# Output projection of a hybrid encoder layer: one fp32 product against three fp32r terms with split operands

### What is the reference?

```python
def token_mix(...):
    ...
    return (g_a * y_a + g_b * y_b) @ w_o          # 512x1024 @ 1024x1024, float32

def reference(...):
    ...
        mix = token_mix(u1, ...)
        x = layer_norm(alpha * x + (1.0 + gt1) * mix, ln1_w[l], ln1_b[l])
        u2 = layer_norm(x) * (1.0 + sc2) + sh2
        ffn = moe_ffn(u2, ...)      # router, 64 experts of width 256, top 8, and one shared expert
        x = layer_norm(alpha * x + (1.0 + gt2) * ffn, ln2_w[l], ln2_b[l])
    return x
```

### What was edited?

`w_o` now lands in a ring of three chunks. ScalarE copies each chunk of the activations and each chunk of `w_o` to fp32r (`y_hi`, `wo_hi`), VectorE subtracts these from the originals (`y_lo`, `wo_lo`), and TensorE does three fp32r products for each one before. A chunk of `w_o` from the fourth on is asked for once the chunk three before it has been split, and x and the rows stand behind the chunks in the same queue. The buffers of the split are given back before `u2T`, `shw` and `hs` are allocated, so the shared expert's weights are asked for only when the projection has ended and the third token tile is out.

```diff
--- before.py
+++ after.py
@@ -1649,6 +1649,7 @@
 GRP, GCOLS = 3, 4
 FIRST_OWN, OWN = 7, 4
 ON_PE = 5
+WO_RAW = 3
 
 
 def row_of(vec):
@@ -1661,10 +1662,8 @@
 
     with ExitStack() as ctx:
         s = Scope(nc, ctx, "mix")
-        wo = s.sb("wo", [P, KC, D])
         rows = s.sb("rows", [P, 5, D])
         xs = s.sb("x", [P, TT, D])
-        u2T = s.sb("u2T", [P, KC, T])
         tmp = s.sb("tmp", [P, D])
         u2n = s.sb("u2n", [P, 2, D])
         st = s.sb("st", [P, 2, 6])
@@ -1672,9 +1671,7 @@
         rstd = s.sb("rstd", [P, 2 * TT])
         rw = s.sb("rw", [P, KC, E])
         rb = s.sb("rb", [P, E])
-        shw = s.sb("shw", [P, KC, 2, F_EXP])
         hT = g["u1T"][:, 0:2]
-        hs = s.sb("hs", [P, 2, T])
         sc = s.sb("sc", [P, TT, E])
         sel = s.sb("sel", [P, TT, E])
         m8 = s.sb("m8", [P, TT, GROUPS, 8])
@@ -1691,13 +1688,22 @@
         iob = s.sb("iob", [E, E])
         cnt = s.sb("cnt", [E, 3])
         rk = s.sb("rk", [P, TT, E])
-        rest = s.sb("rest", [P, TT, E])
+        rest = er
         place = s.sb("place", [P, P])
         cols = s.sb("cols", [P, TT, GRP * GCOLS])
         nb = s.sb("nb", [E, 1])
         nbr = s.sb("nbr", [E, P])
         M = s.sb("M", [E, OVER])
         ci = s.sb("ci", [E, 1])
+        with ExitStack() as until_mixed:
+            def part(name, shape, dt=F32):
+                return until_mixed.enter_context(nc.sbuf_tensor(f"mix_{name}", shape, dt))
+            wo = part("wo", [P, WO_RAW, D])
+            wo_hi, wo_lo = (part(n, [P, KC, D], F32R) for n in ("wo_hi", "wo_lo"))
+            y_hi, y_lo = (part(n, [P, KC, T], F32R) for n in ("y_hi", "y_lo"))
+        u2T = s.sb("u2T", [P, KC, T])
+        shw = s.sb("shw", [P, KC, 2, F_EXP])
+        hs = s.sb("hs", [P, 2, T])
         bank = [s.ps(f"bank{i}") for i in range(8)]
         (u2_normed, scaled, x_in, rows_in, sh_in, mixed, mix_read, var1, std1, u2_ready, tp_done, tp_read, u2_out, cols_set,
          rt_in, h_done, gate_read, up_read, shd_in, sh_silu, logit, score, sel_done, dve, consts, a_ready,
@@ -1706,24 +1712,28 @@
          rt_in h_done gate_read up_read shd_in sh_silu logit score sel_done dve consts a_ready
          pos_done pos_read cnt_done nb_ready ci_done m_ready eb_done x1_out pc acc_sem row1""").split())
         wo_in = [s.sem(f"wo_in{k}") for k in range(KC)]
+        y_high, wo_high, mix_split = s.sem("y_high"), s.sem("wo_high"), s.sem("mix_split")
         block = ctx.enter_context(nc.Block())
 
         @block.sync
         def _(sp):
             for k in range(KC):
-                sp.dma_start(wo[:, k], w_o[0, k * P:(k + 1) * P]).then_inc(wo_in[k], 16)
+                if k >= WO_RAW:
+                    sp.wait_ge(mix_split, 2 * (k - WO_RAW) + 2)
+                sp.dma_start(wo[:, k % WO_RAW], w_o[0, k * P:(k + 1) * P]).then_inc(wo_in[k], 16)
             sp.dma_start(xs[:], x[0].rearrange("(n p) d -> p n d", p=P)).then_inc(x_in, 16)
             mod = g["mod"][0]
             for n, vec in enumerate((mod[2 * D:3 * D], ln1_w[0], ln1_b[0], mod[4 * D:5 * D], mod[3 * D:4 * D])):
                 sp.dma_start(rows[:, n], row_of(vec)).then_inc(rows_in, 16)
             sp.dma_start(rw[:], router_w[0].rearrange("(k p) n -> p k n", p=P)).then_inc(rt_in, 16)
             sp.dma_start(rb[:], row_of(router_b[0])).then_inc(rt_in, 16)
-            sp.dma_start(shw[:, :, 0], sh_gate[0].rearrange("(k p) n -> p k n", p=P)).then_inc(sh_in, 16)
-            sp.dma_start(shw[:, :, 1], sh_up[0].rearrange("(k p) n -> p k n", p=P)).then_inc(sh_in, 16)
             for t in range(TT):
+                if t == TT - 1:
+                    sp.wait_ge(mixed, TT)
+                    sp.dma_start(shw[:, :, 0], sh_gate[0].rearrange("(k p) n -> p k n", p=P)).then_inc(sh_in, 16)
+                    sp.dma_start(shw[:, :, 1], sh_up[0].rearrange("(k p) n -> p k n", p=P)).then_inc(sh_in, 16)
                 sp.wait_ge(u2_ready, t + 1)
                 sp.dma_start(g["u2d"][t * P:(t + 1) * P], xs[:, t]).then_inc(u2_out, 16)
-            sp.wait_ge(mixed, TT)
             sp.dma_start(g["shd"], sh_down[0].rearrange("(c p) n -> p c n", p=P)).then_inc(shd_in, 16)
             sp.wait_ge(u2_out, 16 * TT)
             sp.wait_ge(shd_in, 16)
@@ -1766,10 +1776,11 @@
             for t in range(TT):
                 for k in range(KC):
                     if t == 0:
-                        pe.wait_ge(wo_in[k], 16)
-                    for h in range(2):
-                        ins = nc.tensor.matmul(bank[2 * t + h][:], g["u1T"][:, k, t * P:(t + 1) * P],
-                                               wo[:, k, h * 512:(h + 1) * 512], start=(k == 0), stop=(k == KC - 1))
+                        pe.wait_ge(mix_split, 2 * k + 2)
+                    for n, (y, w) in enumerate(((y_hi, wo_hi), (y_hi, wo_lo), (y_lo, wo_hi))):
+                        for h in range(2):
+                            ins = nc.tensor.matmul(bank[2 * t + h][:], y[:, k, t * P:(t + 1) * P], w[:, k, h * 512:(h + 1) * 512],
+                                                   start=(k == 0 and n == 0), stop=(k == KC - 1 and n == 2))
                 ins.then_inc(mixed, 1)
             pe.wait_ge(mix_read, 2 * TT)
             for t in range(TT):
@@ -1821,6 +1832,10 @@
 
         @block.scalar
         def _(act):
+            for k in range(KC):
+                nc.scalar.activation(y_hi[:, k], g["u1T"][:, k], ACT.Copy).then_inc(y_high, 1)
+                act.wait_ge(wo_in[k], 16)
+                nc.scalar.activation(wo_hi[:, k], wo[:, k % WO_RAW], ACT.Copy).then_inc(wo_high, 1)
             for n in range(2 * TT):
                 act.wait_ge(var1, n + 1)
                 nc.scalar.activation(rstd[:, n:n + 1], mv[:, 1:2], ACT.Sqrt, bias=g["eps"][:, 0:1]).then_inc(std1, 1)
@@ -1834,6 +1849,11 @@
         @block.vector
         def _(v):
             ch = Chain(v, dve)
+            for k in range(KC):
+                v.wait_ge(y_high, k + 1)
+                nc.vector.tensor_tensor(y_lo[:, k], g["u1T"][:, k], y_hi[:, k].bitcast(F32), ALU.subtract).then_inc(mix_split, 1)
+                v.wait_ge(wo_high, k + 1)
+                nc.vector.tensor_tensor(wo_lo[:, k], wo[:, k % WO_RAW], wo_hi[:, k].bitcast(F32), ALU.subtract).then_inc(mix_split, 1)
             v.wait_ge(rows_in, 80)
             ch.mark(nc.vector.tensor_scalar(rows[:, 0], rows[:, 0], 1.0, None, ALU.add))
             ch(nc.vector.tensor_scalar(rows[:, 3], rows[:, 3], 1.0, None, ALU.add))
```

### What does the profiler show before the change?

The page is one execution under the profiler, slowest core; times in us unless marked ns, Lnnn a source line. Parts: engine busy times, 40 slices in busy tenths (PEclk is TensorE's granted clock), DMA queues, the critical chain, the costliest instruction groups (busy, mean ns, idle before and its releaser), DMA issues. The chain is left out here.

```text
span 1915.5 us, 43456 instructions
## 1 busy us (share of the span) xinstructions
PE 1726.2 (90%) x16390; PEld 1252.7 (65%) x16390; DVE 1316.3 (69%) x2264; ACT 826.0 (43%) x1273; POOL 493.5 (26%) x504
## 2 busy tenths in 40 slices
PE   3999999998889888898867869999999999999885
PEld 2787676777677777777733546776776776776542
DVE  3699997652456555655428568888888888887618
ACT  1222224440445545554300045665665666666501
POOL 5000000050345645455203021121121121121114
PEclk9899999999999999999979879999999999999988
DMA  8635763341100100010052089999999999999654
GB/s 276 190 100 170 250 199 109 115 127 69 33 17 24 34 23 21 29 35 15 14 191 79 34 317 351 374 375 353 357 370 353 345 351 342 348 357 351 253 213 190
DMA packets 158580, 371.17 MB, mean 194 GB/s; under 512 B 21506, under 2 KB 95424, under 8 KB 131311
## 3 DMA queue, kind: packets, MB, share of 16 engines
q1 hardware_dynamic: 137920, 335.38, 48.0%
q0 software_dynamic: 20160, 33.60, 4.8%
q10 hardware_dynamic: 367, 0.22, 0.1%
HBM read 356.79 MB, written 52.18 MB: 214 GB/s over the span
## 5 line engine op out<-in xcount | busy, mean ns | idle before, releaser
L2236 DVE TENSOR_TENSOR moe_w_lo<-moe_raw,moe_w_hi 128x1024 fp32r<-128x1024 f32 x272 | 314.9, 1220 | 0.9 <-ACT moe_w_hi L2162 0.9
L2162 ACT ACTIVATE moe_w_hi<-moe_raw 128x1024 fp32r<-128x1024 f32 x272 | 265.1, 1048 | 26.9 <-DMA moe_raw<-in_exp_up 19.7
L2115 PE MATMUL moe_pY<-moe_wd,moe_hT 128*128 128x512 f32 x544 | 244.8, 593 | 0.5 <-ACT moe_hT L2177 0.5
L2105 PE MATMUL moe_pH<-moe_w_hi,moe_x_hi 128*128 128x512 f32 x544 | 219.3, 403 | 10.9 <-issue 8.1
L581 PE MATMUL proj_bank<-u_hi,w_hi 128*128 128x512 f32 x536 | 213.2, 398 | 5.9 <-PEq L74 4.4
L2105 PE MATMUL moe_pH<-moe_w_hi,moe_x_lo 128*128 128x512 f32 x544 | 214.3, 394 | 0.0
L2105 PE MATMUL moe_pH<-moe_w_lo,moe_x_hi 128*128 128x512 f32 x544 | 214.3, 394 | 0.0
L581 PE MATMUL proj_bank<-u_hi,w_lo 128*128 128x512 f32 x536 | 209.6, 391 | 0.0
L581 PE MATMUL proj_bank<-u_lo,w_hi 128*128 128x512 f32 x536 | 209.3, 390 | 0.0
L2033 POOL DMA_INDIRECT moe_xg<-scratch_u2d,moe_idx x70 | 71.3, 1019 | 468.2 <-ACT moe_y L2183 450.4
L2115 PEld LDWEIGHTS moe_pY<-moe_wd,moe_hT 128*128 128x128 f32 x544 | 98.2, 190 | 98.3 <-issue 97.6
(11 more groups left out here) (404 smaller groups left out, 3291.3 us busy)
## 6 DMA issues: line engine op xcount, KB each, us to landing
moe_raw<-in_exp_gate SPq DMA_DIRECT2D x68, 1024.0 KB, 6.7
moe_raw<-in_exp_up SPq DMA_DIRECT2D x68, 1024.0 KB, 10.5
moe_wd<-in_exp_down SPq DMA_DIRECT2D x68, 1024.0 KB, 11.3
w<-in_w_in SPq DMA_DIRECT2D x59, 512.0 KB, 4.0
pre<-in_ada_w SPq DMA_DIRECT2D x10, 2048.0 KB, 9.3
last_yb<-scratch_ybuf SPq DMA_DIRECT2D x4, 2560.0 KB, 25.7
scratch_rkv<-proj_st SPq DMA_DIRECT2D x24, 256.0 KB, 2.0
last_yb<-scratch_ybuf SPq DMA_DIRECT2D x4, 1536.0 KB, 20.1
```

The source lines that it names most:

```text
L2105: ins = nc.tensor.matmul(pH[:], a[:, k], w[p][:, k].rearrange("p w f -> p (w f)"), start=(k == 0 and n == 0), stop=(k == KC - 1 and n == 2))
L2115: ins = nc.tensor.matmul(pY[h][:], hT[:, f], wd[q][:, f, h * 512:(h + 1) * 512], start=(f == 0), stop=(f == 1))
L2162: nc.scalar.activation(w_hi[p][:, ks].rearrange("p k w f -> p w k f"), raw[p][:, :, ks], ACT.Copy) \
L2236: nc.vector.tensor_tensor(w_lo[p][:, ks].rearrange("p k w f -> p w k f"), raw[p][:, :, ks], w_hi[p][:, ks].rearrange("p k w f -> p w k f") ...
```

### How fast was the old version?

| what | value |
|---|---|
| median of 3 runs | 1919.08 us (1916.35 to 1920.47) |
| profiled execution: time, span | 1917.47 us, 1915.5 us |
| granted TensorE clock, mean | 0.967 |
| busy share: TensorE, VectorE, ScalarE, GpSimd | 90%, 69%, 43%, 26% |
| output projection, first to last matmul | 984.9 to 1041.6 us of the span |

### What was predicted before the run?

The prediction took VectorE's chain of four tiles, started by the rows' landing, as the bound, not TensorE. Rows +4.2 us late, less something for a faster-draining queue, gave +3.6 us: 1922.7 us, range 1918.5 to 1926.5.

### What happened to the run time?

Run time stayed within half a per cent, up by 0.36%.

The changed kernel took 1926.36 us in the median of 18 runs, against 1918.41 us for the kernel before in as many: the ratio is 1.0036 with a 95% interval of 1.0027 to 1.0045, so 5.2 to 8.6 us slower. The medians differ by 7.95 us, inside that interval. The profiled execution has a span of 1925.5 us.

A forecast was written before the change was run, and what follows sets the result against it.

The forecast's parts named there:

- TensorE doesn't bound the projection: Output projection: with fp32r passes it ends some 7 us sooner, into a wait, worth nothing.
- The split work fits in VectorE's old wait: VectorE before the norms: its split work, done by 1002, fits in its old 27.3 us wait for the rows.
- The shared expert's weights, asked for late, arrive in time: Shared expert: weights asked for near 1052 should land by 1060, ahead of their use at 1069.
- the delay of the rows: DMA queue before the norms: rows land about 1011.1 instead of 1006.9, +4.2 us.
- The 0.6 us taken off: DMA queue: deduction for faster draining without the shared expert's weights, taking +4.2 us to +3.6 us.
- The case for a faster kernel: Rows no later with three chunks; shorter projection takes off 1 us, warmer stage 3 more: 1915 us; faster 0.07.

### Why was the prediction right, and too small?

- **Main cause.** The kernel is 0.36% slower (0.27 to 0.45%, 5 to 9 us) because x and the five parameter rows land late. They stand behind the weights in one queue, and five of the eight requests for weights now wait until an earlier chunk has been split into its high and low parts, which frees a place in the ring of three. VectorE's first work on the rows starts 33.8 us after the stage's first request instead of 26.3, and its chain of four tiles, nearly 12 us each, sets the end of the stage. With a buffer for each chunk, and thus no waits in the queue, the rest of the change cost nothing: ratio 1.0001 (0.9990 to 1.0012), rows at 26.2 us. With the old float32 projection and only x and the rows asked for late, the rows were 9.1 us later and the kernel 8.2 to 14.4 us slower. This is what the prediction named as the cause. Its sum was too small, 3.6 us, and the measured median of 1926.36 us is only 0.14 us below the upper end of its range: that it stayed inside is in part luck.
- **"TensorE doesn't bound the projection": right.** The prediction said that a projection some 7 us shorter would end in a wait. In the changed kernel it ended only 1.9 us sooner on the count from the first request (59.1 against 61.0), since tile 0 had to wait for the splits. In the kernel with a buffer for each chunk it ended 8.0 us sooner, and the time didn't move.
- **"The split work fits in VectorE's old wait": right.** The last split ends about 23 us after the first request (1001.15 − 978.01), and VectorE still waits 10.64 us for the rows. In the kernel with a buffer for each chunk the last split ended at 18.7 us, 7.5 us ahead of the rows.
- **"The shared expert's weights, asked for late, arrive in time": right.** Their products start as soon as the router's are over, at 1079.02, with no wait shown ahead of them; the weights had been asked for at 1054.1.
- **The term that was mis-sized: the delay of the rows.** It was put at 4.2 us and measured 7.5. Chunk 7, the last, was asked for at 15.5 us after the first request, against 14.9 predicted: 0.6 us of the 3.3 missing. The other 2.7 lie behind it. For chunk 7, x and the rows, 5.2 MB, the prediction allowed 1.7 us to start, a figure that no row carries, and 13.9 us at 350 to 400 GB/s, 15.6 us in all; it took 1011.80 − 993.5 = 18.3 us. The stretch, with its busy times, the granted clock, the DMA share and, last, GB/s:

```profile
993.50:1011.80 18.30, 15.56 (x58) 11.75 (x58) 5.35 (x7) 3.28 (x5) 0.00 (x0) 0.91 0.91 323
```

  At 323 GB/s that is some 5.9 MB, 0.7 more than the sum counts. Chunk 6 was still under way when chunk 7 was asked for (it landed at 995.33), and the router's weights were asked for behind the rows. Counted by landings, chunk 7 took 5.3 us from its request (998.84 − 993.5) where 3.0 had been allowed, and x and the rows 13.0 us more where 12.7 had been; but x was asked for 0.35 us after chunk 7, so their transfers overlap. How the 2.7 us divide between the start, the other bytes and the rate isn't shown.
- **The 0.6 us taken off had no ground.** It stood for a queue that drains faster without the shared expert's weights. With a buffer for each chunk these weights were asked for as late as in the changed kernel, and the rows were ready 26.2 us after the first request, against 26.3 with them in the queue: 0.1 us.
- **The case for a faster kernel.** The prediction gave it a chance of 0.07. It asked that a ring of three keep the queue full and that the work behind the projection run at a higher clock. The DMA engines were busy for 0.6 to 0.7 of the time up to 998 instead of all of it, and the router's products were slower in the profiled execution (11.8 against 7.4 us), not faster. The length of these products doesn't follow the wait behind the projection: 11.8 us after a wait of 12.1 and 13.6 after one of 10.6, but 7.4 after one of 11.0; and with the ring kept and x and the rows asked for ahead of chunk 3 (the fourth), 13.2 us after a wait of 3.6. In the changed kernel, filling the wait with 12 products more gave 7.4 us and the same ratio as the change, 1.0037 (1.0024 to 1.0049) against 1.0036. The traces show a low clock, 0.50 to 0.66, in the second wait, that of some 10 us ahead of the later transposes, in all six kernels. What decides whether the router's products then run at 1.2 or 2.4 GHz stays open. The interval of the kernel without the ring (up to 1.0012) bounds the mean cost of the clock there to 2.3 us.
- **The order of the queue alone is no cure.** With x and the rows ahead of chunk 3 and the ring kept, the ratio was 1.0035 (1.0025 to 1.0046): VectorE waited 11.5 us for chunk 3 instead, and its first tile started 34.4 us after the first request, against 35.1 in the changed kernel and 27.6 before.

The Trainium skill, page "DMA: Bandwidth & Descriptors", section "Anatomy of one DMA — SWDGE (gpsimd) path", says that DMA engines don't wait on semaphores: the wait is on the issuing sequencer, before dispatch. The trace agrees: the eight requests of the sync queue take 15.80 us instead of 3.99, and x, which depends on no split, is asked for 11.8 us later. The Trainium skill's page "TensorE: Matmul & The Clock Gate", section "What's actually happening", says that the throttled clock is the default and activity releases it; the trace agrees in TensorE's waits, with 0.58 granted in the mean of the first, of 12.11 us, and 0.50 in the second, of 9.43. It does not in the router's products, where the clock fell with TensorE at work, and there the measurement counts.

### What carries over to other kernels?

A wait for a free buffer put into a queue holds back every request behind it, also those that don't need the buffer. Look at who needs these first, and find the chunks memory that is idle in that stretch (here the norm's own output tiles) before making a ring. Ahead of making an engine's work shorter, see what waits for its results: here VectorE had a chain of four tiles that began with a transfer, and neither a projection that ended 8 us sooner nor 10.5 us of products more behind it changed the end. And when requests come one by one, don't price the last of them and the bytes behind it as if the queue were empty and then at once at its full rate: here 5.2 MB needed 18.3 us, 287 GB/s, where a start of 1.7 us and 350 to 400 GB/s had given 15.6.

### What did the runs show of the hardware?

The granted clock fell while the trace shows TensorE at work without a gap: in the changed kernel the router's products of 64 columns kept it busy from 1067.46 to 1079, and the clock went from 1.00 (1067 to 1069) to 0.54 (1069 to 1079) and 0.50 in the following 4 us. Ahead of them TensorE had waited 9.43 us and run the later transposes with short waits of 0.29 and 0.78 us. It came back, to a mean of 0.98, while products of 512 columns ran behind them:

```profile
1067.00:1069.00 2.00, 1.54 (x14) 1.54 (x14) 0.41 (x1) 0.00 (x0) 0.00 (x0) 1.00 0.94 309
...
1079.00:1083.00 4.00, 4.00 (x7) 1.81 (x7) 2.89 (x21) 1.85 (x5) 0.00 (x0) 0.50 0.01 2
1083.00:1095.00 12.00, 12.00 (x28) 5.00 (x26) 10.36 (x72) 0.60 (x1) 0.00 (x0) 0.98 0.00 0
```

The same 64 records took 7.36 us in three of the six profiled kernels and 11.77, 13.21 and 13.59 us in the other three, so the difference of two single executions of this kernel can be off by 4 to 6 us for this reason alone.
